# One plain slab pair fewer in the up product of a ConvFFN, with the token differences and the weight splits around it rearranged

## The diff under test

`PLAIN` becomes 2. The half slots of the split ring get another order. The plain slabs of pair 1 get their high parts from ScalarE (`plain_high`) and only their low parts from GpSimd. VectorE makes all four token differences one after another, with the low parts, ahead of any convolution; the convolutions and gatings of pairs 0 and 1 move into the first and second fast pair. ScalarE's copies and GELUs move accordingly.

```diff
@@ -68,7 +68,8 @@
 
 HB = TOK // 2
 CB = HB // 2
-PLAIN = 3
+PLAIN = 2
+SLOT = dict(P1=2, P6=3, P2=4, P7=5, P5=0, P4=1, P3=6)
 PRODUCTS = ["P1", "P6", "P2", "P7", "P5", "P4", "P3"]
 PLAIN_ORDER = [("u", 0, 0), ("u", 0, 1), ("v", 0, 0), ("v", 0, 1), ("u", 1, 0), ("v", 1, 0), ("u", 1, 1), ("v", 1, 1)]
 GAP = 2
@@ -298,7 +299,7 @@
 
     def ring_part(lo, name):
 
-        return (o_rl if lo else o_rh) + BLOCK * dict(P1=0, P2=1, P6=2, P4=3, P7=4, P5=5)[name]
+        return (o_rl if lo else o_rh) + BLOCK * SLOT[name]
 
     o_tb = [R1 + 32 * HB * i for i in range(3)]
     o_raw_u = o_raw + 4 * D * (S_FFN % NRAW)
@@ -424,6 +425,7 @@
     up_full = sem("up_full")
     up_act = sem("up_act")
     up_dve = sem("up_dve")
+    plain_highs = sem("plain_highs")
     w_high = sem("w_high")
     w_ready = sem("w_ready")
     sums_made = sem("sums_made")
@@ -878,13 +880,13 @@
             for f in range(PLAIN - 1):
                 up_load(f + 2, 0)
                 up_load(f + 2, 1)
-            for f in range(PLAIN - 1):
-                y_store(f)
             for f in range(PLAIN - 1, FT - 2):
                 for j in range(2):
                     up_load(f + 2, j)
                     if j == 0 and f >= PLAIN:
                         y_store(f - 1)
+                if f == PLAIN - 1:
+                    y_store(0)
             y_store(FT - 3)
             for i, load in enumerate(LOADS):
                 if i == 2 * HK:
@@ -927,7 +929,7 @@
 
         def slot(name):
 
-            i = dict(P1=0, P2=1, P6=2, P4=3, P7=4, P5=5, P3=6)[name]
+            i = SLOT[name]
             if i == 6:
                 return ws_h[:, :, :], ws_l[:, :, :]
             return tuple(w[:, i // 2, 4 * (i % 2):4 * (i % 2) + 4, :] for w in (ring_h, ring_l))
@@ -1008,13 +1010,9 @@
 
                 for j in range(2):
                     n = S_FFN + 2 * f + j
-                    pool.wait_ge(raw_in[n % NRAW], 16 * (n // NRAW + 1))
-                    if n - NSPL >= S_FFN:
-                        g, i = divmod(n - NSPL - S_FFN, 2)
-                        pool.wait_ge(up_full, plain_done(g, (6, 7)[i]))
-                    else:
-                        pool.wait_ge(chunk_full, CHUNKS)
-                    ring_split(n)
+                    pool.wait_ge(plain_highs, 2 * (f - 1) + j + 1)
+                    nc.gpsimd.tensor_tensor(flat(ring_l[:, n % NSPL]), flat(raw[:, n % NRAW]),
+                                            flat(ring_h[:, n % NSPL]).bitcast(F32), ALU.subtract).then_inc(slab_split, 1)
 
             def weight_sums(f):
 
@@ -2051,12 +2049,22 @@
                 if f > PLAIN:
                     act.wait_ge(up_full, product_done(f - 1, name, 1))
                 else:
-                    act.wait_ge(up_full, dict(P1=plain_done(PLAIN - 2, 7), P2=plain_done(PLAIN - 2, 7),
-                                              P6=plain_done(PLAIN - 1, 6), P4=plain_done(PLAIN - 1, 6),
-                                              P7=plain_done(PLAIN - 1, 7), P5=plain_done(PLAIN - 1, 7),
+                    act.wait_ge(up_full, dict(P1=plain_done(PLAIN - 2, 7), P6=plain_done(PLAIN - 2, 7),
+                                              P2=plain_done(PLAIN - 1, 6), P7=plain_done(PLAIN - 1, 6),
+                                              P5=plain_done(PLAIN - 1, 7), P4=plain_done(PLAIN - 1, 7),
                                               P3=plain_done(PLAIN - 1, 7))[name])
                 h, _, x = weight_block(f, name)
                 copy(h, x).then_inc(w_high, 1)
+
+            def plain_high(i):
+
+                n = S_FFN + 2 + i
+                act.wait_ge(raw_in[n % NRAW], 16 * (n // NRAW + 1))
+                if i:
+                    act.wait_ge(up_full, plain_done(0, 6))
+                else:
+                    act.wait_ge(chunk_full, CHUNKS)
+                copy(ring_h[:, n % NSPL], raw[:, n % NRAW]).then_inc(plain_highs, 1)
 
             def token_high(i):
 
@@ -2144,32 +2152,31 @@
             for f in range(PLAIN):
                 for i in range(len(PLAIN_ORDER)):
                     plain_evict(f, i)
+                    if f == 0 and i == 2:
+                        plain_high(0)
                     if f == 0 and i == 4:
                         mix_high(NT)
-                    if f == 1 and i == 1:
+                    if f == 0 and i == 6:
+                        plain_high(1)
+                    if f == 1 and i == 2:
                         token_high(2)
-                    if f == 1 and i == 3:
-                        gelu(0)
+                    if f == 1 and i == 4:
+                        weight_high(PLAIN, "P1")
+                        weight_high(PLAIN, "P6")
                     if f == 1 and i == 5:
                         token_high(0)
-                    if f == 2 and i == 1:
+                    if f == 1 and i == 7:
+                        weight_high(PLAIN, "P2")
                         token_high(3)
-                    if f == 2 and i == 3:
-                        gelu(1)
-                    if f == PLAIN - 1 and i == 4:
-                        weight_high(PLAIN, "P1")
-                    if f == PLAIN - 1 and i == 6:
-                        weight_high(PLAIN, "P6")
-                        weight_high(PLAIN, "P2")
-                    if f == PLAIN - 1 and i == 7:
-                        for name in PRODUCTS[3:]:
-                            weight_high(PLAIN, name)
+                        weight_high(PLAIN, "P7")
             for f in range(PLAIN, FT):
                 more = f + 1 < FT
                 p1_out(f, 0)
                 p1_out(f, 1)
                 if f == PLAIN:
                     token_high(1)
+                    for name in PRODUCTS[4:]:
+                        weight_high(f, name)
                 if more:
                     weight_high(f + 1, "P1")
                     weight_high(f + 1, "P6")
@@ -2177,10 +2184,12 @@
                 c11_out(f, 1)
                 if more:
                     weight_high(f + 1, "P2")
-                gelu(f - 1)
+                gelu(0 if f == PLAIN else f - 1)
                 if more:
                     for name in PRODUCTS[3:]:
                         weight_high(f + 1, name)
+                if f == PLAIN:
+                    gelu(f - 1)
             operand_highs(0)
             operand_highs(1)
             sample_high(0)
@@ -2902,28 +2911,28 @@
 
             first_tokens()
             last_tokens()
-            conv_taps(0, (0, 1, 2))
             token_low(2)
+            other_tokens()
             token_low(0)
-            other_tokens()
-            gated(0)
-            conv_taps(1, (0, 1, 2))
             token_low(3)
-            gated(1)
+            token_low(1)
             for f in range(PLAIN, FT):
-                conv_taps(f - 1, (0, 1))
+                if f > PLAIN:
+                    conv_taps(f - 1, (0, 1))
                 u_sum(f, "u2", 0)
                 u_sum(f, "u2", 1)
-                conv_taps(f - 1, (2,))
-                if f == PLAIN:
-                    token_low(1)
+                conv_taps(*((0, (0, 1, 2)) if f == PLAIN else (f - 1, (2,))))
                 u_sum(f, "u3", 0)
                 u_sum(f, "u3", 1)
+                if f <= PLAIN + 1:
+                    gated(f - PLAIN)
+                    dve.wait_ge(y_done, f - PLAIN + 1)
                 out_sum(f, "c22", 0)
                 out_sum(f, "c22", 1)
                 if f + 1 == FT:
                     operand_lows(0)
-                gated(f - 1)
+                if f > PLAIN:
+                    gated(f - 1)
                 if f + 1 == FT:
                     operand_lows(1)
                     sample_low(0)
@@ -2934,6 +2943,8 @@
                     operand_lows(3)
                 out_sum(f, "c12", 0)
                 out_sum(f, "c12", 1)
+                if f == PLAIN:
+                    conv_taps(f - 1, (0, 1, 2))
             conv_taps(FT - 1, (0, 1, 2))
             gated(FT - 1)
```

## What the kernel has to compute

```python
def conv_ffn(h, conv_past, w_up, conv_w, conv_b, w_down):      # h: (1056 tokens, 1024), w_up: (1024, 2 * 2816)
    t = h.shape[1]
    u, g = jnp.split(jnp.einsum('btd,df->btf', h, w_up), 2, axis=-1)
    u_ext = jnp.concatenate([conv_past.astype(u.dtype), u], axis=1)
    c = conv_b + u_ext[:, 0:t] * conv_w[0]
    for i in range(1, CONV_W):
        c = c + u_ext[:, i:i + t] * conv_w[i]
    y = jax.nn.gelu(c, approximate=True) * g
    return jnp.einsum('btf,fd->btd', y, w_down), u_ext[:, -(CONV_W - 1):]
```

## Baseline

| | |
|---|---|
| median of 3 runs | 1567.58 us (1566.83 to 1568.66) |
| the profiled execution | 1569.79 us, its span 1568.0 us, granted clock 0.989 |
| PE (TensorE matmul) | busy 1506.5 us, 96% |
| DVE (VectorE) | 1028.7 us, 66% |
| ACT (ScalarE) | 599.9 us, 38% |
| POOL (GpSimd) | 617.4 us, 39% |
| the chain that ended last | PE 78%, DVE 13%, ACT 2%, DMA 2% of the span |
| plain pair f = 2 | 907.7 to 931.1 us |
| first fast pair, f = 3 | 931.1 to 955.0 us |
| second fast pair, f = 4 | 955.0 to 975.5 us |

### Profiler output for the unedited kernel

One profiled execution on the slowest core, in us unless ns is written; L12 is line 12 of the kernel. 1 busy time (PEld: TensorE's weight loads), 2 busy tenths in 40 slices (PEclk: granted clock), 3 DMA queues, 4 the chain that ended last, 5 costly groups with the idle time before them and its releaser, 6 DMA issues.

```text
span 1568.0 us, 25757 instructions
## 1 busy us (share of the span) xinstructions
PE 1506.5 (96%) x9819; PEld 1405.5 (90%) x9819; DVE 1028.7 (66%) x2020; ACT 599.9 (38%) x1248; POOL 617.4 (39%) x405
## 2 busy tenths in 40 slices
PE   6999999999999999999999999999999999999996
PEld 5899999999998988889787999999999999778885
DVE  6866667767674359866444796655555555578976
ACT  5133534435341235646323243233333322444463
POOL 6522232222221332225231568878787782000104
PEclk9999999999999999999999999999999999999998
DMA  6232222222122630128431112322222228723557
GB/s 197 69 87 69 73 91 65 73 69 69 30 96 74 233 105 27 52 67 287 163 114 58 44 56 83 95 73 79 80 70 70 82 83 275 243 92 114 177 189 136
DMA packets 156185, 164.87 MB, mean 105 GB/s; under 512 B 13973, under 2 KB 121881, under 8 KB 156065
## 3 DMA queue, kind: packets, MB, share of 16 engines
q1 hardware_dynamic: 119113, 108.30, 21.9%
q10 hardware_dynamic: 34840, 51.14, 9.7%
q0 software_dynamic: 2112, 3.80, 1.7%
HBM read 125.03 MB, written 39.85 MB: 105 GB/s over the span
## 4 chain that ended last, share of the span: by engine, by line
PE 78%; DVE 13%; ACT 2%; DMA 2%; issue 2%; POOL 2%; ACTq 1%; SPq 0%; DVEq 0%; POOLq 0%
PE bank L1095 16%; PE bank L1097 15%; PE bank L1096 15%; PE bank L1101 6%; PE bank L1103 6%; PE bank L1102 6%; PE bank L1127 4%; PE bank L1236 2%; PE bank L1207 1%; PE bank L1206 1%; DVE rowsn L2335 1%; DVE kl L2356 1%; DMA fox<-d_mfox 1%; PE bank L1575 1%; PE bank L1577 1%
## 5 line engine op out<-in xcount | busy, mean ns | idle before, releaser
L943 POOL TENSOR_TENSOR ring_h<-raw,att 128x1024 fp32r<-128x1024 f32 x48 | 101.7, 2119 | 511.4 <-PE bank L1097 501.8
L1095 PE MATMUL bank<-ht_h,ring_h 128*128 128x352 f32 x816 | 270.3, 331 | 2.0 <-POOL ring_l L944 1.6
L1097 PE MATMUL bank<-ht_h,ring_l 128*128 128x352 f32 x816 | 264.7, 324 | 0.0
L1096 PE MATMUL bank<-ht_l,ring_h 128*128 128x352 f32 x816 | 264.0, 324 | 0.0
L1095 PE MATMUL bank<-m_h,ring_h 128*128 128x264 f32 x648 | 184.2, 284 | 2.6 <-POOL ring_l L1035 1.3
L1096 PE MATMUL bank<-m_l,ring_h 128*128 128x264 f32 x648 | 184.2, 284 | 0.0
L1097 PE MATMUL bank<-m_h,ring_l 128*128 128x264 f32 x648 | 183.9, 284 | 0.0
L1095 PEld LDWEIGHTS bank<-ht_h,ring_h 128*128 128x128 f32 x816 | 155.0, 190 | 5.5 <-POOL ring_l L944 2.1
L1096 PEld LDWEIGHTS bank<-ht_l,ring_h 128*128 128x128 f32 x816 | 155.7, 191 | 0.7
L1097 PEld LDWEIGHTS bank<-ht_h,ring_l 128*128 128x128 f32 x816 | 155.1, 190 | 0.0
L944 POOL TENSOR_TENSOR ring_l<-raw,ring_h 128x1024 fp32r<-128x1024 f32 x48 | 129.8, 2704 | 3.8
(11 more groups left out here) (367 smaller groups left out, 3839.1 us busy)
## 6 DMA issues: line engine op xcount, KB each, us to landing
raw<-in_w_up SPq DMA_DIRECT2D x44, 512.0 KB, 3.8
raw<-in_w_in SPq DMA_DIRECT2D x34, 512.0 KB, 3.8
rb<-in_w_down SPq DMA_DIRECT2D x66, 256.0 KB, 2.9
d_y<-conv SPq DMA_DIRECT2D x22, 529.0 KB, 3.0
d_gate<-gst ACTq DMA_DIRECT2D x48, 176.0 KB, 1.9
a<-d_y SPq DMA_DIRECT2D x33, 256.0 KB, 5.5
ra<-d_y SPq DMA_DIRECT2D x33, 256.0 KB, 3.2
gm<-d_gate ACTq DMA_DIRECT2D x8, 528.0 KB, 4.2
```

The costliest lines, as they stand in the source:

```text
L943: order.link(nc.gpsimd.tensor_tensor(high, src, zero.to_broadcast(list(src.shape)), ALU.add))
L1095: nc.tensor.matmul(out, wh, xh, start=start, stop=False, skip_group_check=onto)
L1096: nc.tensor.matmul(out, wh, xl, start=False, stop=False, skip_group_check=onto)
L1097: return nc.tensor.matmul(out, wl, xh, start=False, stop=stop, skip_group_check=onto)
```

## A guess before measuring

TensorE was taken to bound the kernel. 2.9 us won, the old 3.4 gone, some 12 of new waits in the first split pair and 1 to 2 in the second: 7 us slower, 1574.5 us, range 1568.5 to 1579.5.

## Measured

Run time went up by 1.2%.

The changed kernel takes 1585.27 us (median of 4 runs, 1581.94 to 1591.1) against 1568.12 us before (4 runs, 1566.83 to 1570.48): ratio 1.0117, 95% interval 1.0102 to 1.0132, 17 us slower. The profiled execution is the quickest of its four (span 1580.1 us). It reached the up product 4.5 us earlier than the profiled execution before: the first eviction group of u stands at 861.76 instead of 866.28 us. So times are compared here from a common point. From pair 1's first u eviction to the start of the last P3 matmul on the high part of its weights it was 887.70 to 1322.3 us before, 434.6 us, and 883.18 to 1334.6 us after, 451.4 us. These 16.8 us more are as much as the medians lost.

A forecast was written before the change was run, and what follows sets the result against it.

The forecast's parts named there:

- The dropped matmuls: Up product on TensorE: turning one plain pair into a seven-product pair removes 24 of 192 matmuls, 2.9 us won.
- old 3.4 us of waiting: First split pair before the change: its 23.90 us were said to hold about 3.4 us of waiting, counted as gone.
- Waits of 2 us ahead of P2 and 3 ahead of P7: First split pair: P2 waits 2 us and P7 about 3 more, the third token difference taking some 9 to 10 us.
- P3 behind c22: First split pair: c22 waits for pair 0's gating, near 937; P3, due about 925 without waits, starts then or later.
- P1's eviction in the second fast pair behind the GELU of pair 1: Second split pair: P1's eviction stands behind pair 1's GELU, 1 to 2 us more.
- The first split pair ends at about 940: End of the first split pair, started at about 907.7 us, with some 12 us of new waits in it.
- The second at 962: End of the second split pair, 1 to 2 us of new waits in it; before, that point was 955.0.

## Afterwards

### Why the direction was right and the size wrong

The forecast was 7 us slower, 1574.5 us in a range of 1568.5 to 1579.5; measured were 17 us slower, 1585.27 us, outside it.

The main cause of the slowdown is that TensorE, which stood still 2.5 us in the up product before, stands still 15.5 us in the first fast pairs, and restarts after each of the three long waits at half clock, 6.5 us more; 24 matmuls fewer give back 2.9 us. The waits come from preparations that the third plain pair had hidden. In the 23.40 us of that pair VectorE was busy 22.79 us; with the pair gone this work stands ahead of TensorE, and the changed orders of three engines added waits that no data asked for. With the orders of SyncE, ScalarE and VectorE corrected together, still with two plain pairs, the kernel took 1572.3 us: 5.6 us above the kernel before timed beside it instead of 17.2, and 11.5 of the 16.8 us in the traces. Two operations of VectorE less in pair 0's convolution made that 1569.4 us, two more in pair 1's 1567.4, which is the time before (ratio 1.0009, 0.9998 to 1.0021).

Times of the forecast are given below less 4.5 us, since the profiled execution of the changed kernel reached the up product 4.5 us earlier than that of the kernel before. A fast pair runs the products P1, P6, P2, P7, P5, P4, P3; c22 is the quarter of v that VectorE makes from P5, and P3 is added into the same output bank once c22 is read from it.

**The dropped matmuls, 2.9 us won: right.** The pace of the fast pairs is unchanged where nothing waits and the granted clock is 1.00. The "old 3.4 us of waiting" of the first fast pair before were smaller, 2.5 us (1.3 and 1.2): its window of 23.90 us also held 5 matmuls more than the 20.50 us that it was compared with.

**Waits of 2 us ahead of P2 and 3 ahead of P7, for the late token differences: right in sum, wrong in place.** P2 did not wait and P7 waited 4.5 us. The third token difference started about 2.5 us earlier than forecast. With the low part of the first difference put behind the sum that P7 needs, P7 waited 1.1 us.

**P3 behind c22, which waits for pair 0's gating, its GELU and the next pair's sums: right.** This was the largest term. The GELU was forecast to end near 930.5 and the gating near 932.5, and they ended at 931.3 and 932.6 us. Moving the GELU alone ahead of the copy that waits for the sums took the 5.1 us wait away altogether. That the times agree so closely is in part luck. The forecast's own terms (P4's low part done at 916.5, the GELU's start 11 us later, 1.1 us for it) give an end of 928.6 us, 2 us before the time that it states. Measured were 917.5 for the low part and 12.7 us to the GELU's start, with an ACT_TABLE_LOAD of 1.28 us in between that the kernel before did not have there.

**P1's eviction in the second fast pair behind the GELU of pair 1, 1 to 2 us: right in kind,** 0.9 us. It was small only because the other long waits gave that GELU time. When the store or the GELU of pair 0 was moved alone, it grew to 4.1 and 4.3 us, which is why these two runs gained only 2.4 and 3.3 us in the traces.

**"The first split pair ends at about 940", 935.5 here: the step that failed in size.** The pair ended at 938.5 us. P3 started 0.6 us later than forecast, and its matmuls, counted at full pace, ran at 0.22 us each instead of 0.122, at a granted clock of 0.50. The forecast had nothing for the slow clock behind a wait. Of the 6.5 us that it cost, the 2.2 behind P7's wait did not delay P3, which waited for c22 in any case; 2.6 came in P3 and 1.8 in pair 4. The granted clock was 0.50 to 0.59 over the 5 us behind waits of 4.5 to 5.1 us, and 1.00 ahead of them. The Trainium skill ("TensorE: Matmul & The Clock Gate", § HAM oscillation — how this bites in real kernels) describes a kernel in which the waits between bursts of matmuls send TensorE back to half clock; these three waits agree with it.

**"The second at 962", with 1 to 2 us of waits: the step that missed a wait, and the larger miss.** Its length was right: TensorE was through with the second fast pair at 960.4 us, 2.9 us later than forecast, and it had begun 3.0 us late. The wait stood right behind it. The prediction followed the weight sums of pair 3 but not those of pair 4. The v slab of pair 4 stands in SyncE's queue behind the store of pair 1's y, and the gating that this store waits for had been moved from the plain pairs into the middle of pair 3. The slab was issued at 953.73 us, GpSimd idled 17.5 us for it, and P1 of pair 4 waited 5.0 us and then ran 1.8 us slow. With the store behind both loads that wait was gone.

So the 10 us between forecast and result are about 3 us in the first fast pair (P3's slow matmuls and late start) and 7 us behind the second (the wait of pair 4 and the slow clock behind it).

### What to carry to other kernels

A stage of plain work in front of a pipelined one may be the room in which another engine prepares: read that engine's busy time in the stage (here 22.79 of 23.40 us) before it is cut short. When work is moved later, look through every in-order queue, the one that issues DMAs too, for what now stands behind it without needing it. Count a wait of TensorE of 2.4 us or more at its length plus 1.5 to 2.8 us of slow matmuls behind it, as 15 of 16 such waits had here, and mend such waits together: mended one at a time they gave 2.4, 3.3 and -0.4 us, together 11.5.

### What the runs showed of the hardware that was not expected

Each wait of TensorE of 4.5 to 5.1 us in the changed kernel cost about 2 us again, at a granted clock of 0.50 to 0.59 over the next 5 us; the wait of 0.9 us left it at 1.00. Over all the kernels timed here, 15 of 16 waits of 2.4 to 5.1 us had slow matmuls behind them, which cost 1.5 to 2.8 us by their starts against a pace of 0.122 us. The length of a wait alone does not tell what it costs. With all three orders corrected a wait of 3.0 us left the granted clock at 1.00, while with pair 0's two operations left out as well a wait of 2.4 us was followed by 4.9 us at a mean of 0.65, 1.5 us lost; with pair 1's out too, 2.4 us again cost 1.6. With only the GELU moved, a wait of 4.3 us was followed first by about 1 us at full pace and then by 3.5 us at half pace, also 1.5 us lost. No run here tells what decides this.

Work that comes earlier on GpSimd can make VectorE later: two convolution taps took 2.68 us alone and 4.68 beside GpSimd's sums, whose own operations went from 1.29 to 2.2 us. With the slab load made more than 17 us earlier by moving the store, pair 1's convolution ended 2.1 us later, and a wait elsewhere grew from 0.9 to 4.1 us, by these 2.1 and by the 1.1 us that TensorE came sooner.
